# Values and split probabilities of the first seven local attention units, one slot later in each group

## The chip, the cores and the metric

One core of a Trainium2 chip runs the whole layer. The metric is the device time of one execution in microseconds (us); several executions are timed, and one is profiled. The profile shows TensorE (PE, with its weight loads as PEld), VectorE (DVE), ScalarE (ACT), GpSimd (POOL), the DMA queues that SyncE (SP) and ScalarE issue, and the waits between them.

## The reference

One residual layer: a normalised input goes through one wide projection, whose columns feed three groups of heads, and their gated outputs through one output projection.

```python
def reference(...):
    h = rmsnorm(x, ln_gain)
    q_a, k_a, v_a, g_a, b_c, c_c, x_c, g_c, q_m, g_m = split(h @ w_in)
    o_a = swa_sink_attention(q_a, k_a, v_a, ...)   # 16 heads of 64, chunks of 64 queries, 128 keys
    o_c = short_gated_conv(b_c, c_c, x_c, conv_w)  # 3 taps
    o_m = memory_cross_attention(q_m, mem_h, ...)  # 4 heads of 128, 256 memory tokens
    mixed = concat([silu(g_a) * o_a, silu(g_c) * o_c, silu(g_m) * o_m])
    return x + mixed @ w_out
```

There are 2048 tokens and 2048 channels. The sliding-window attention is banded: a chunk of 64 queries sees its own and the previous chunk, with a relative bias and a learned sink in the softmax.

## The kernel before

**Dense work.** Each float32 product is made of three matmuls: both factors are split into a rounded high part and the low part that is left, and high x high, high x low and low x high are summed. ScalarE rounds (`w_hi`, line 855), GpSimd subtracts (`w_lo`, line 730), TensorE multiplies (lines 1750 to 1752).

**Groups and slots.** After 16 slots for the memory tokens the projection runs over four groups of 512 tokens. A group has 52 slots: 4 for the keys and values, then 8 each for the blocks QA0, QA1, QM, C, X and B. A slot is 24 matmuls of 512 columns, for which SP loads one piece of weights, ScalarE makes the high and GpSimd the low part. All engines run their instructions strictly in the order in which the program lists them, and all list them by slot: each has a loop over the 52 slots and looks up in tables what else belongs to a slot. Then follow 224 slots of gates and output projection, which the change doesn't touch.

**Units.** The attention runs between the slots, in 24 units a group (`UNIT_AT`): local units A (head half a, chunk c) and memory units M. Units 0 to 7 are the eight chunks of the first half; their scores are made at the end of slots 17, 19, ..., 31. The second half's follow in slots 33, 35, ..., 47, the memory units' in slots 34, 36, ..., 48. A local unit goes through:

- scores: 8 small matmuls behind the slot's dense ones (`scores`, line 1896);
- softmax on VectorE, with the exponentials on ScalarE, and a turn of the probabilities into `blocks_t` (line 1507), which waits until the values of unit u-2 are made;
- the move: SP copies `blocks_t` to `probs_t` by four DMAs. It stands at position s+6 of SP's order, ahead of the weights of that slot;
- the split: ScalarE rounds `probs_t` to `pt_hi` (`probs_high`, line 1050), VectorE subtracts to `pt_lo` (`probs_low`, line 1431). Both stand in the slot that `SPLIT_AT` gives;
- values: two matmuls, lines 1924 and 1925, at the end of the slot that `VALUES_AT` gives. If the slot has scores as well, values go first;
- in the same slot ScalarE copies the low half of the result out (`attention_out`, line 1065) and VectorE adds the high half (`attention_sum`, line 1443).

The order within a slot matters. ScalarE: high part of weights two slots ahead, `attention_out`, `probs_high`, then DMA issues, then the exponentials. VectorE: `attention_sum`, `probs_low`, softmax and turn, then the query work (`query_means`, line 1396; `scale_queries`, line 1409; `turn_queries`, line 1425), which stands in slots 12 to 30 by tables of its own.

```python
if s in VALUES_AT and UNIT[VALUES_AT[s]][0] == "A":
    attention_sum(g, VALUES_AT[s])
if s in SPLIT_AT:
    probs_low(g, SPLIT_AT[s])
if s in SCORES_AT:
    softmax(g, SCORES_AT[s])
    turn_probs(g, SCORES_AT[s])
```

GpSimd makes the low parts of the weights, roots for the normalisations (line 737) and sums of weights (lines 757 to 763).

Of the kernel before, what the change touches and what calls it, by code (L numbers as in the profile page):

```python
# [81 lines left out]
UNIT = [UNIT_AT[s] for s in UNIT_SLOTS]  # L82
# [4 lines left out]
FIRST_OF = {0: 0, 1: UNIT.index(("A", 1, 0)), 2: UNIT.index(("M", 0, 0))}  # L87
SCORES_AT = {s: u for u, s in enumerate(UNIT_SLOTS)}
MOVE_POS = {GROUP_SLOTS * g + s + 6: (g, u) for g in range(GROUPS) for s, u in SCORES_AT.items()}
SPLIT_AT = {s + 2: u for s, u in SCORES_AT.items() if UNIT[u][0] == "A"}  # L90
VALUES_AT = {s + 3: u for s, u in SCORES_AT.items()}
CONV_FIRST_AT = 44
CONV_UNIT = {45: 0, 47: 1}
CONV_AT = {49: 2, 50: 3}
# [98 lines left out]
def program(nc, x, mem, ln_gain, w_in, q_norm_a, k_norm_a, sinks, conv_w, mem_ln_gain, w_mem_kv,  # L193
# [5 lines left out]
    with ctx:  # L199
# [638 lines left out]
        def _(act):  # L838
# [11 lines left out]
            def high(slot_mod, count, early_slot=False):  # L850
                act.wait_ge(raw_in[slot_mod], (count - slot_mod) * 4 + 16)
                for half in range(2):
                    if not early_slot:
                        act.wait_ge(half_used, 2 * (count - 2) + half + 1)
                    nc.scalar.activation(w_hi[:, 2 * (slot_mod % 2) + half, :],  # L855
                                         raw[:, slot_mod, HALF * half:HALF * half + HALF],
                                         ACT.Copy).then_inc(hi_ready, 1)
# [185 lines left out]
            def probs_high(g, u):  # L1043
                U = g * UNITS + u
                act.wait_ge(moved[u % 2], g * 768 + (u // 2) * 64 + 64)
                if LOCAL[u]:
                    act.wait_ge(valued, g * UNITS + LOCAL.index(LOCAL[u] - 1) + 2)
                else:
                    act.wait_ge(valued, g * UNITS + 1)
                nc.scalar.activation(pt_hi[:, :], probs_t[:, u % 2, :, :].rearrange("p a q -> p (a q)"),  # L1050
                                     ACT.Copy).then_inc(pt_high, 1)

            def attention_out(g, u):
                U = g * UNITS + u
                act.wait_ge(valued, U + 2)
                kind, a, c = UNIT[u]
                if kind == "M":
                    to = ungated[:, 12 + 2 * c:14 + 2 * c, :].rearrange(
                        "p b (t i q) -> p b t i q", t=TT, i=4)[:, :, :, a, :]
                    nc.scalar.activation(to, ps_o[:, 0:256].rearrange("p (h t q) -> p h t q", h=2, t=TT),  # L1060
                                         ACT.Copy).then_inc(o_ready, 1)
                else:
                    o = ps_o[:, :].rearrange("p (b h e q) -> p h b e q", b=4, h=2, e=2)
                    for h in range(2):
                        cp = nc.scalar.activation(
                            ungated[64 * h:64 * h + 64, 4 * a:4 * a + 4, CHUNK * c:CHUNK * c + CHUNK
                                    ].rearrange("p b (e q) -> p b e q", e=2),
                            o[64:128, h], ACT.Copy)
                    cp.then_inc(o_low, 1)
# [70 lines left out]
            for g in range(GROUPS):  # L1140
                base = g * GROUP_SLOTS + MEM_SLOTS
                last = g == GROUPS - 1
                for s in range(GROUP_SLOTS):
# [13 lines left out]
                    high((s + 2) % 4, base + s + 2)  # L1157
                    if s in VALUES_AT:
                        attention_out(g, VALUES_AT[s])
                    if s in SPLIT_AT:  # L1160
                        probs_high(g, SPLIT_AT[s])
                    if s in T_STORE_AT:
# [111 lines left out]
        def _(dve):  # L1274
# [84 lines left out]
            def keys_in(g):  # L1359

                dve.wait_ge(k_turned, g + 3)
                nc.vector.tensor_copy(keys[:, :, 0:CHUNK],
                                      keys[:, :, TOK:TOK + CHUNK]).then_inc(k_ready, 1)
                dve.wait_ge(k_ready, g * 2 + 1)
                for a in range(A_KV):
                    for half in range(2):
                        last = nc.vector.tensor_scalar(
                            keys[64 * half:64 * half + 64, a, CHUNK:],
                            ps_t[64 * a:64 * a + 64, :], key_gain[64 * a:64 * a + 64, 0:1], None,
                            ALU.mult)  # L1370
                last.then_inc(k_ready, 1)
# [57 lines left out]
            def probs_low(g, u):  # L1429
                dve.wait_ge(pt_high, g * LOCAL_UNITS + LOCAL[u] + 1)  # L1430
                nc.vector.tensor_tensor(pt_lo[:, :],
                                        probs_t[:, u % 2, :, :].rearrange("p a q -> p (a q)"),
                                        pt_hi[:, :].bitcast(F32), ALU.subtract).then_inc(probs_t_ready, 1)

            def attention_sum(g, u):

                dve.wait_ge(o_low, g * LOCAL_UNITS + LOCAL[u] + 1)
                a, c = UNIT[u][1:]
                hi = ps_o[0:64, :].rearrange("p (b h e q) -> p h b e q", b=4, h=2, e=2)
                for h in range(2):  # L1440
                    o = ungated[64 * h:64 * h + 64, 4 * a:4 * a + 4, CHUNK * c:CHUNK * c + CHUNK
                                ].rearrange("p b (e q) -> p b e q", e=2)
                    last = nc.vector.tensor_tensor(o, hi[:, h], o, ALU.add)
                last.then_inc(o_ready, 1)
# [237 lines left out]
            for g in range(GROUPS):  # L1682
                base = g * GROUP_SLOTS + MEM_SLOTS
                last = g == GROUPS - 1
                for s in range(GROUP_SLOTS):
# [10 lines left out]
                    if s == K_TURN_SLOT:  # L1696
                        keys_in(g)
# [5 lines that stand above are left out]
# [37 lines left out]
        def _(pe):  # L1740
# [20 lines left out]
            def feature_slot(s, par, count, uses):  # L1761

                edge_slot = s == 0 or s == SB_SLOTS - 1
                pe.wait_ge(lo_ready, 2 * count + (2 if edge_slot else 1))
                for h, kk, b in in_order(1, 4, edge_slot):
                    if s == 0 and h == 0:
                        pe.wait_ge(bank_free[b], uses)
                    if not edge_slot and h == 1 and b == 0:
                        pe.wait_ge(lo_ready, 2 * count + 2)
                    k, c = 2 * s + h, P * b  # L1770
                    last = split_product(
                        acc[b][:, :], (w_hi[:, 2 * par + h, c:c + P], w_lo[:, 2 * par + h, c:c + P]),
                        (h_hi[:, k, :], h_lo[:, k, :]), k == 0, k == KT - 1)
                    if s == SB_SLOTS - 1 and h == 1 and b < 3:
                        last.then_inc(dense_done, 1)
                    if b == 3:
                        last.then_inc(half_used, 1)
# [124 lines left out]
            def values(g, u):  # L1902
                U = g * UNITS + u
                kind, a, c = UNIT[u]
                if kind == "M":
                    pe.wait_ge(moved[u % 2], g * 768 + (u // 2) * 64 + 64)
                else:
                    pe.wait_ge(probs_t_ready, g * LOCAL_UNITS + LOCAL[u] + 2)
                pe.wait_ge(o_ready, U + 1)
                if kind == "M":  # L1910
                    turned_probs = probs_t[:, u % 2, :, :].rearrange("p i (b a) -> p b i a", b=4)
                    for h in range(2):
                        head = 2 * c + h
                        for m in range(2):
                            last = nc.tensor.matmul(ps_o[:, P * h:P * h + P],
                                                    mem_v[:, m, P * head:P * head + P],
                                                    turned_probs[:, 2 * h + m],
                                                    start=(m == 0), stop=(m == 1))
                else:
                    if LOCAL[u] == 0:  # L1920
                        pe.wait_ge(v_ready, g + 1)

                    v = vals[:, c, a].rearrange("p b c -> p (b c)")
                    nc.tensor.matmul(ps_o[:, :], v, pt_hi[:, :], start=True, stop=False)
                    last = nc.tensor.matmul(ps_o[:, :], v, pt_lo[:, :], start=False, stop=True)
                last.then_inc(valued, 1)
# [41 lines left out]
            for g in range(GROUPS):  # L1968
                base = g * GROUP_SLOTS + MEM_SLOTS
                at = 0  # L1970
                for j, name in enumerate(BLOCKS):
                    uses = g * USES + MEM_USES + j
                    for s in range(KV_SLOTS if name == "KV" else SB_SLOTS):
# [6 lines left out]
                        else:  # L1980
                            feature_slot(s, at % 2, base + at, uses)
                        if at in VALUES_AT:
                            values(g, VALUES_AT[at])
                        if at in SCORES_AT:
# [43 lines left out]
```

## Time and profile before

| | us |
|---|---|
| median of 3 runs (2702.12 to 2705.3) | 2703.84 |
| the profiled execution | 2702.28 |
| its span, first to last instruction | 2700.3 |
| TensorE busy in the span | 2598.1 (96%) |
| VectorE busy | 1818.4 (67%) |
| ScalarE busy | 1260.5 (47%) |
| GpSimd busy | 1794.3 (66%) |

The profile shows one execution. Matmuls overlap in the pipeline: one is drawn 0.39 us long though the next starts 0.23 us after it. In lists in order of time, the bracket at the end of a row is the time that the engine sat idle ahead of it and what ended that.

### The profile page before, as it was taken

What the parts mean: (1) busy time and instruction counts of PE and PEld (TensorE: products, weight loads), DVE (VectorE), ACT (ScalarE), POOL (GpSimd) and SP (SyncE); (2) the same over time, 40 slices, a digit from 0 to 9 for tenths busy, and PEclk for the clock granted to TensorE, in tenths of its full rate; (3) what the DMA queues carried; (4) which work ended last, traced back from release to release, by engine and by line L of the source; (5) the groups of instructions that cost most, each with busy time, mean ns of one, the idle gap of its engine ahead of it and who ended that gap; (6) DMA issues with size and microseconds to landing.
All of it is one profiled execution on the core that took longest, in us unless ns stands there. A gap on an engine that the chain in (4) does not pass through costs nothing.

```text
span 2700.3 us, 33800 instructions
## 1 busy us (share of the span) xinstructions
PE 2598.1 (96%) x12092; PEld 2130.5 (79%) x12092; DVE 1818.4 (67%) x2220; ACT 1260.5 (47%) x2661; POOL 1794.3 (66%) x1238
## 2 busy tenths in 40 slices
PE   8999999999989999899999999999999999999999
PEld 6877788777877778777788888878888888878887
DVE  4446675566755666565668775878687785788677
ACT  6444453444444544444454454444444444444443
POOL 6576556866577665677654676777667576676666
PEclk9999999999999999999999999999999999999999
DMA  8575756767567665675667544345555444334533
GB/s 256 179 253 191 234 155 210 271 204 225 154 208 258 216 220 165 203 244 189 227 202 224 192 149 132 95 144 166 190 172 177 127 135 147 93 109 145 173 123 137
DMA packets 323850, 492.25 MB, mean 182 GB/s; under 512 B 17942, under 2 KB 134756, under 8 KB 317540
## 3 DMA queue, kind: packets, MB, share of 16 engines
q1 hardware_dynamic: 209076, 299.25, 36.4%
q10 hardware_dynamic: 114608, 190.85, 20.6%
q8 instruction: 96, 1.57, 0.2%
q14 instruction: 70, 0.57, 0.1%
HBM read 367.61 MB, written 97.25 MB: 172 GB/s over the span
## 4 chain that ended last, share of the span: by engine, by line
PE 54%; DVE 20%; issue 7%; ACT 6%; POOL 5%; DMA 4%; SPq 2%; ACTq 0%; DVEq 0%
PE acc L1750 6%; PE acc L1752 6%; PE acc L1751 6%; PE acc L1822 6%; PE acc L1824 6%; PE acc L1826 6%; DMA probs_t<-blocks_t 3%; DVE a_lo L1639 3%; POOL w_lo L730 2%; SPq L605 2%; DVE s_sum L1634 2%; ACT probs L1039 2%; DVE blocks_t L1507 1%; PE ps_s L1822 1%; PE ps_o L1826 1%
## 5 line engine op out<-in xcount | busy, mean ns | idle before, releaser
L730 POOL TENSOR_TENSOR w_lo<-raw,w_hi 128x512 fp32r<-128x512 f32 x896 | 1271.7, 1434 | 824.4 <-ACT w_hi L855 821.0
L855 ACT ACTIVATE w_hi<-raw 128x512 fp32r<-128x512 f32 x896 | 547.5, 628 | 770.5 <-PE ps_o L1826 259.0
L1750 PE MATMUL acc<-w_hi,h_hi 128*128 128x512 f32 (+1 forms) x1024 | 379.8, 371 | 40.9 <-POOL w_lo L730 19.4
L1751 PE MATMUL acc<-w_lo,h_hi 128*128 128x512 f32 (+1 forms) x1024 | 374.4, 366 | 0.0
L1752 PE MATMUL acc<-w_hi,h_lo 128*128 128x512 f32 (+1 forms) x1024 | 374.1, 365 | 0.0
L1750 PE MATMUL acc<-h_hi,w_hi 128*128 128x512 f32 x768 | 312.7, 407 | 14.0 <-ACT ungated L1014 5.7
L1752 PE MATMUL acc<-h_hi,w_lo 128*128 128x512 f32 x768 | 300.9, 392 | 0.0
L1751 PE MATMUL acc<-h_lo,w_hi 128*128 128x512 f32 x768 | 300.7, 392 | 0.0
L1750 PEld LDWEIGHTS acc<-w_hi,h_hi 128*128 128x128 f32 x1024 | 196.0, 191 | 81.9 <-POOL w_lo L730 28.2
L1639 DVE TENSOR_TENSOR a_lo<-s_sum,a_hi 128x512 fp32r<-128x512 f32 x192 | 225.0, 1206 | 37.3 <-ACT a_hi L1137 33.7
L1752 PEld LDWEIGHTS acc<-w_hi,h_lo 128*128 128x128 f32 x1024 | 196.0, 191 | 30.7
L1751 PEld LDWEIGHTS acc<-w_lo,h_hi 128*128 128x128 f32 x1024 | 196.3, 192 | 28.5
L1137 ACT ACTIVATE a_hi<-s_sum 128x512 fp32r<-128x512 f32 x192 | 117.2, 628 | 146.3 <-DVE s_sum L1634 145.9
L1750 PEld LDWEIGHTS acc<-h_hi,w_hi 128*128 128x128 f32 x768 | 144.9, 189 | 51.4 <-POOL w_lo L730 12.3
L1822 PE MATMUL acc<-w_hi,a_hi 128*128 128x512 f32 x448 | 175.7, 392 | 6.3 <-DVE a_lo L1639 6.1
L1822 PE MATMUL acc<-a_hi,w_hi 128*128 128x512 f32 x448 | 175.0, 391 | 1.6 <-DVE a_lo L1639 1.4
L1826 PE MATMUL acc<-w_hi,a_lo 128*128 128x512 f32 x448 | 175.1, 391 | 0.0
L1824 PE MATMUL acc<-w_lo,a_hi 128*128 128x512 f32 x448 | 175.0, 391 | 0.0
L1826 PE MATMUL acc<-a_hi,w_lo 128*128 128x512 f32 x448 | 174.4, 389 | 0.0
L1824 PE MATMUL acc<-a_lo,w_hi 128*128 128x512 f32 x448 | 174.3, 389 | 0.0
L1752 PEld LDWEIGHTS acc<-h_hi,w_lo 128*128 128x128 f32 x768 | 144.7, 188 | 31.7
L1751 PEld LDWEIGHTS acc<-h_lo,w_hi 128*128 128x128 f32 x768 | 145.1, 189 | 28.9
(276 smaller groups left out, 5461.4 us busy)
## 6 DMA issues: line engine op xcount, KB each, us to landing
raw<-in_w_in SPq DMA_DIRECT2D x256, 512.0 KB, 4.2
raw<-w_sums SPq DMA_DIRECT2D x128, 512.0 KB, 3.7
w_sums<-stage ACTq DMA_DIRECT2D x32, 1024.0 KB, 5.4
probs_t<-blocks_t SPq DMA_DIRECT2D x384, 64.0 KB, 2.2
raw<-in_w_out SPq DMA_DIRECT2D x48, 512.0 KB, 3.7
stage<-in_w_in ACTq DMA_DIRECT2D x32, 512.0 KB, 4.9
h_rows<-early ACTq DMA_DIRECT2D x16, 1024.0 KB, 7.2
half_rows<-ungated ACTq DMA_DIRECT2D x16, 1024.0 KB, 7.7
```

The costliest lines, as they stand in the source:

```text
L605: sp.dma_start(probs_t[:, u % 2, i, :], blocks_t[32 * i:32 * i + 32, u % 2, :, :]).then_inc(moved[u % 2], 16)
L730: nc.gpsimd.tensor_tensor(w_lo[:, at, :], raw[:, slot_mod, HALF * half:HALF * half + HALF], w_hi[:, at, :].bitcast(F32), ALU.subtract).the ...
L855: nc.scalar.activation(w_hi[:, 2 * (slot_mod % 2) + half, :], raw[:, slot_mod, HALF * half:HALF * half + HALF], ACT.Copy).then_inc(hi_read ...
L1039: e = nc.scalar.activation(s, s, ACT.Exp, bias=shift[:, p:p + 1], accum_out=total[:, p:p + 1])
L1137: nc.scalar.activation(in_32s(a_parts(j, h)[0]), a_source(j, h), ACT.Copy).then_inc(a_hi_ready, 1)
L1639: nc.vector.tensor_tensor(in_32s(lo), a_source(j, h), in_32s(hi.bitcast(F32)), ALU.subtract).then_inc(a_lo_ready, 1)
L1750: nc.tensor.matmul(dst, st[0], mv[0], start=first, stop=False)
L1751: nc.tensor.matmul(dst, st[0], mv[1], start=False, stop=False)
L1752: return nc.tensor.matmul(dst, st[1], mv[0], start=False, stop=last)
L1822: nc.tensor.matmul(banks[t][:, :], st[0], mv[0], start=first, stop=False, skip_group_check=True)
L1824: nc.tensor.matmul(banks[t][:, :], st[0], mv[1], start=False, stop=False, skip_group_check=True)
L1826: last = nc.tensor.matmul(banks[t][:, :], st[1], mv[0], start=False, stop=s == 3 and h == 1, skip_group_check=True)
```

## The change

Two tables get a term that is 1 for the units ahead of the last chunk of the first half, units 0 to 6, and 0 for all others:

```diff
-SPLIT_AT = {s + 2: u for s, u in SCORES_AT.items() if UNIT[u][0] == "A"}
-VALUES_AT = {s + 3: u for s, u in SCORES_AT.items()}
+LATE_UNITS = UNIT.index(("A", 0, 7))
+SPLIT_AT = {s + 2 + (u < LATE_UNITS): u for s, u in SCORES_AT.items() if UNIT[u][0] == "A"}
+VALUES_AT = {s + 3 + (u < LATE_UNITS): u for s, u in SCORES_AT.items()}
```

Units 0 to 6 (scores in slots 17 to 29) had their split in slots 19 to 31 and their values in slots 20 to 32. Now the split is in slots 20 to 32 and the values in slots 21 to 33. Unit 7 stays: split in slot 33, values in slot 34. So in slots 21 to 33 TensorE makes the values of one unit and then the scores of the unit two further on; ScalarE and VectorE follow with their parts.

## Rows read from the trace of the kernel before

**Rows 1.** Waits of TensorE, whole span: total us, times, longest.
```profile
PE ps_o L1924 <- DVE pt_lo L1431: 18.9, 14, 3.0
PE acc L1750 <- DVE ungated L1563: 18.8, 3, 7.1
PE acc L1750 <- ACT ungated L1014: 5.7, 4, 1.6
```

**Rows 2.** The same in slots 17 (then 23) to 36 of each group in turn.
```profile
PE ps_o L1924 <- DVE pt_lo L1431: 4.4, 4, 2.4
PE acc L1750 <- POOL w_lo L730: 1.2, 4, 0.4
...
PE ps_o L1924 <- DVE pt_lo L1431: 5.8, 3, 3.0
...
PE ps_o L1924 <- DVE pt_lo L1431: 4.3, 3, 2.4
...
PE ps_o L1924 <- DVE pt_lo L1431: 3.1, 3, 2.4
```

**Rows 3.** Chain that ended last, third group: start us, us, what.
```profile
957.78 0.64 ACT pt_hi L1050
...
974.91 6.20 DMA q_rows<-ungated
```

**Rows 4.** TensorE in order of time, third group: start us, us, instruction.
```profile
897.75 0.39 PE L1750 MATMUL acc<-w_hi,h_hi 128*128 128x512 f32 x1
...
909.95 0.39 PE L1750 MATMUL acc<-w_hi,h_hi 128*128 128x512 f32 x1
...
947.90 0.50 PE L1924 MATMUL ps_o<-pt_hi,vals 128*128 128x512 f32 x1 [1.17 <-DVE pt_lo L1431]
```

**Rows 5.** VectorE in order of time, slots 27 to 32 of the third group.
```profile
947.76 0.42 DVE L1470 TENSOR_TENSOR probs<-ps_s,bias 128x256 f32<-128x256 f32 x1
...
949.47 0.17 DVE L1488 TENSOR_TENSOR sink_in<-sink,shift 128x4 f32<-128x4 f32 x1
...
952.58 1.10 DVE L1507 STREAM_TRANSPOSE blocks_t<-probs 128x512 f32<-128x512 f32 x1
953.61 0.80 DVE L1443 TENSOR_TENSOR ungated<-ps_o,ungated 64x256 f32<-64x256 f32 x2
954.44 2.29 DVE L1396 TENSOR_REDUCE q_sq<-ungated 128x16 f32<-128x2048 f32 x1
...
959.06 0.42 DVE L1470 TENSOR_TENSOR probs<-ps_s,bias 128x256 f32<-128x256 f32 x1
...
961.22 1.21 DVE L1488 TENSOR_TENSOR sink_in<-sink,shift 128x4 f32<-128x4 f32 x1
...
967.78 2.25 DVE L1409 TENSOR_TENSOR early<-early,q_scale 128x2048 f32<-128x2048 f32 x1
...
970.82 4.06 DVE L1425 STREAM_TRANSPOSE ungated<-early 128x512 f32<-128x512 f32 x4
```

**Rows 6.** ScalarE in order of time, slots 27 to 29 of the third group.
```profile
941.39 1.92 ACT L1008 ACTIVATE ungated<-early 128x2048 f32<-128x2048 f32 x1 [0.19 <-ACT early L1003]
...
952.48 0.77 ACT L1065 ACTIVATE ungated<-ps_o 64x256 f32<-64x256 f32 x2
...
954.14 0.63 ACT L855 ACTIVATE w_hi<-raw 128x512 fp32r<-128x512 f32 x1 [0.23 <-PE acc L1752]
```

**Rows 7.** GpSimd in order of time, the third group.
```profile
957.02 2.90 POOL L737 TENSOR_TENSOR q_scale<-q_mean,minus_half 128x16 f32<-128x16 f32 x1 [2.07 <-DVE q_mean L1400]
959.88 2.53 POOL L730 TENSOR_TENSOR w_lo<-raw,w_hi 128x512 fp32r<-128x512 f32 x2
```

**Rows 8.** Windows behind long waits: busy us (instructions), then PEclk, the granted clock's share, DMA.
```profile
599.70:606.40 6.70, 6.63 (x23) 5.36 (x24) 4.64 (x13) 4.18 (x14) 2.53 (x2) 0.75 0.46 152
1323.30:1326.60 3.30, 3.30 (x9) 2.61 (x8) 1.35 (x6) 2.58 (x11) 0.23 (x1) 0.50 0.99 294
```

**Rows 9.** Window from slot 36 to 51 of the first group.
```profile
301.90:413.90 112.00, 109.47 (x534) 90.31 (x535) 81.57 (x130) 59.92 (x174) 68.72 (x50) 1.00 0.67 196
```

## The prediction

> **What bounds the kernel now.** I read the page first: TensorE is the engine that the end hangs on, so what counts is where TensorE waits. The view of its waits over the whole span [rows 1] has the one that this change can touch: 18.9 us in 14 waits of the first values matmul (line 1924) for `pt_lo`, at most 3.0 us each. I then asked for the same view in the stretch of each group from slot 17 to slot 36, where the local units of the first head half run: 4.4, 5.8, 4.3 and 3.1 us in 13 waits, 17.6 us in all [rows 2]. The reader is to see that these waits recur in each group and that nothing else there is as long. In time order they sit at the values of units 3, 4, 6 and 7 (slots 26, 28, 32 and 34); the one at unit 4 of the third group is shown [rows 4].
>
> The chain that ended last [rows 3] and VectorE in order of time [rows 5] say why. In slot s (odd) VectorE first makes the low part of unit u-1 and then does the softmax of unit u. So low part, softmax, turn, move by DMA, high part and next low part are one ring. Unstretched it takes 11.3 us: bias add to bias add is 959.06 - 947.76 [rows 5], of which softmax and turn are 5.92 (947.76 to 953.68) and the move with its issue 4.1 (953.68 to 957.78, [rows 3]). Two slots without a wait take TensorE 909.95 - 897.75 = 12.20 us [rows 4]. The ring fits only while nothing else is in it. In the pass that begins at 959.06 the softmax takes 8.7 us (to 967.78, the next instruction's start), the query scaling 2.25, a sum of about 0.8 and four query transposes 4.06 us follow: 959.06 to 974.88 is 15.8 us [rows 5], and TensorE pays the difference.
>
> **What a wait costs.** Idle time is counted from the drawn end of the matmul before, 0.39 us behind its start, where the next would have started after 0.23; so each wait, as that of 1.17 us [rows 4], costs 0.16 more than it shows. 13 waits: 17.6 + 13 x 0.16 = 19.7 us.
>
> **The change, part by part.** It adds and removes no instruction. Units 0 to 6 get their high and low parts in even slots s+3 and their values at the end of odd slots s+4, right ahead of the scores of unit u+2; unit 7 keeps slots 33 and 34. TensorE's own work is therefore taken at nothing; values directly followed by scores are not in the trace, and a break between the two kinds of matmul is worth at most the 0.16 above, so 28 units bound this by 4.5 us either way. No queue of SP's or GpSimd's is reordered: the move stays at position s+6 of SP's queue and only its release changes.
>
> What moves on VectorE: in an odd slot the sum of unit u-2 stands ahead of the softmax of unit u, and the low part goes behind it into the next slot. The softmax no longer waits for a DMA; it waits for TensorE's values of the same slot and for ScalarE's copy out. With E the end of an odd slot's dense part: values two matmuls, 0.45; ScalarE rounds one half of weights at E, 0.63, and copies out, 0.77 [rows 6], to E+1.45; sum 0.80 to E+2.25; softmax and turn 5.92 to E+8.2 [rows 5]. Before, the softmax of unit 6 ended at 967.8 [rows 5], 13.6 us behind its slot's end at 954.14 [rows 6]. The even slot ends at E+6.6, the high part at E+8.0, the low part at E+8.9, and the values want it at E+12.2: 3.3 us in hand. The move (4.1 us, done by E+12.3) is wanted only in the third slot after, near E+18: it has 5 us. Other VectorE work that lies between low part and next sum is covered up to 13.65 - 8.9 = 4.7 us; beyond that it delays the next softmax.
>
> I walked this through slots 27 to 34, where the most other work lies, with 0 at the end of slot 27's dense part.
> - Slot 27: ScalarE empties the query block and squares it (1.92, [rows 6]), so the copy out ends at 4.6, the sum at 5.4, the softmax at 11.3, the low part of unit 4 at 12.0 to 12.6. Slot 29 ends at 12.5. Wait 0.1.
> - Slots 28, 29: query squares are summed (2.29, [rows 5]), the sum of unit 4 ends at 15.4. The softmax is between 5.92 and 8.7 us; I take 7.5, because its first small operations now fall beside GpSimd's 2.90 us root and not under its low parts [rows 7]. It ends at 22.9, the query scaling at 25.1, the low part of unit 5 at 25.8. Slot 31 ends at 24.65. Wait 1.15 (bounds: none, and 2.5).
> - Slots 30, 31: transposes 4.06 to 29.8, sum 30.6, softmax of unit 7 36.5, low part of unit 6 37.2. Slot 33 ends at 38.0. No wait (bound 2.1 with 8.7).
> - Unit 7: SP holds its move behind the reload of the queries, which waits 6.20 us for the store that starts at the end of the transposes [rows 3]: 29.8 + 6.2 = 36.0, no later than the turn. Even with a 6 us move the low part is there at 43.9, and slot 34 ends at 44.6. No wait.
>
> So 19.7 us go and 4 x 1.25 = 5.0 come back in slots 29 and 31.
>
> Three smaller terms. (1) From slot 23 on TensorE also waits shortly for weights' low parts, 12 times, 3.3 us shown in the four groups, 1.2 of it in the first [rows 2]. ScalarE holds the next weights behind an exponential that now comes some 4 us earlier; the wait at the block's edge, slot 28, stays. I take 3 (bounds 0 and 3.3 + 12 x 0.16 = 5.2). (2) Slot 36 waits for ScalarE's copy of the C block, 4 times, 5.7 us [rows 1], because the softmax of unit 8 starts late behind unit 7's low part; by the walk it starts 0.9 us earlier. I take 1.5 (bounds 0 and 6.3). (3) In the stretch after the longest wait TensorE's granted clock is 0.75 over 6.7 us, and after one in the last group 0.50 over 3.3 us [rows 8], that is 1.2 for 2.4 GHz; at full clock 1.7 + 1.65 us would go. The 2.4 us waits of the first and third group show no such stretch, so I take 2 (bounds 0 and 3.3).
>
> Sum: 19.7 - 5.0 + 3 + 1.5 + 2 = 21.2 us. The profiled execution took 2702.28 us (2700.3 span and 2.0 around it), so 2681.1; the median of the runs is 1.56 above it: 2682.6, forecast **2682**.
>
> **A rule that speaks against it.** On VectorE the same small add (`sink_in`) takes 0.17 and 1.21 us; the long one, at 961.22, ends at 962.43, within 0.02 us of GpSimd's low parts that began at 959.88 [rows 5, 7], and this is where 5.92 becomes 8.7. The Trainium skill, page SBUF — State Buffer, section "Who interferes with whom", says that a VectorE instruction with two SBUF inputs and a GpSimd instruction that reads SBUF exclude each other, the later one waiting the whole instruction. By that rule, the trace agrees, and the sum would be near the second rival's if every moved softmax met GpSimd.
>
> **The rivals.**
> 1. Nothing is left at values in slots 29 and 31, and all smaller terms come in full: 19.7 + 5.2 + 6.3 + 3.3 = 34.5, so about 2669. For it: 3.3 us in hand at the plain slots. Against: slots 29 to 31 hold 2.25 + 4.06 us of query work.
> 2. The stall only changes place. If the softmaxes of units 5, 6 and 7 each take 8.7 us, waits are 3.0 in slot 29, 2.5 in slot 31 and 2.1 in slot 33: 7.6 a group, 30 us, less the 19.7 and the 3: 2711 with nothing else, 2702 if only the units 6 and 7 are hit (4.6 a group, 18.4; the terms (2) and (3) gone). For it: the stretched softmax [rows 5]. Against: before, units 5 and 7 took 5.9 us, and GpSimd's next work again starts only when the exponentials are done.
> 3. Slower: VectorE's ring through TensorE. Each softmax now waits for values of its own slot, so low part 0.7, values 0.5, copy out 1.4, sum 0.8, softmax, and next low part are a ring of 9.3 us with 5.92. It decides from 12.2 us: 8.7 and 2 us of query work that is not covered make 14.2, 2 us for each of 28 units, 56, less 22.7: about 2737. For it: each part is in the trace. Against: query work stands in seven of the twelve slots from 20 to 31, but only that of 29 and 30 exceeds its cover in the walk, and two extremes would have to meet in every pair.
> 4. Given back: VectorE keeps TensorE waiting at three group ends, up to 7.1 us [rows 1], and a TensorE that comes earlier might wait longer there: about 2700. Against: the stretch of slots 36 to 51 takes 112.0 us in every group ([rows 9], one window of four), though the waits before it differ by 2.7 us [rows 2].
>
> **How the numbers follow.** A measurement of this kernel tells about 0.2%, 5.4 us, from no change. Forecast, 2674 to 2692: 0.60. Rival 1: 0.13. A gain of 5.4 to 12 us, by part of rival 2 or 4: 0.11. Within 5.4 us (the rest of 2 and 4): 0.11. Slower (2 in full, 3): 0.05. Faster is 0.60 + 0.13 + 0.11 = 0.84. The range leaves out under 0.2: the slower cases, most of the unchanged ones, and what lies below 2671; 2671 to 2699.
>
> **What would show it.** In the changed profile: TensorE's waits for `pt_lo` fall from 18.9 to about 5 us, in slots 29 and 31; softmax ends some 8 to 9 us behind the dense end of slots 21 to 25; ScalarE's wait for the moved probabilities (not the values) shrinks; the stretch of slots 17 to 35 takes about 121 us, that of 36 to 51 112 or a little less. Wrong if `pt_lo` waits of the same sum appear at odd slots, if the waits for weights' low parts grow, or if the group ends grow by what was won.

## The result and the profile after

The changed kernel takes 2684.4 us (median of 4 executions, 2684.2 to 2690.0) against 2704.6 of the kernel before on the same chip: a ratio of 0.9931, with a 95% interval of 0.9914 to 0.9948. The forecast was 2682 and its range 2671 to 2699. The profiled execution took 2684.32 us with a span of 2682.5, 17.8 less than before. In the rows below, every line number behind line 89 is one higher than before: `pt_lo` is made in L1432, the values are L1925, the dense matmuls L1751 to L1753. (In experiments 6 and 7 they are one to three lines further down again.)

The waits of TensorE in the whole span, changed kernel (total us, times, longest), answer to [rows 1]:

```profile
PE acc L1751 <- POOL w_lo L731: 20.3, 18, 2.2
PE acc L1751 <- DVE ungated L1564: 18.6, 3, 7.2
PE ps_o L1925 <- DVE pt_lo L1432: 10.6, 5, 2.2
```

and the same view in slots 17 to 36 of the third group answers to [rows 2]:

```profile
PE ps_o L1925 <- DVE pt_lo L1432: 2.2, 1, 2.2
PE acc L1751 <- POOL w_lo L731: 1.0, 1, 1.0
PE acc L1751 <- ACT ungated L1015: 0.8, 1, 0.8
```

The waits for `pt_lo` went from 13 to 4 in these stretches. Each group has one left, of 2.2 us, always at the values of unit 5 in slot 31. (The fifth of the whole span belongs to the second head half, in slot 50 of the last group, and was there before.) The waits for weights' low parts were 24.8 us in 30 before; in slots 21 to 36 none is left. The wait at slot 36 for ScalarE's copy of the C block was 5.7 us in 4 and is now 0.8 us, in the third group alone.

Windows of the changed kernel: slots 17 to 35 of the four groups, then slots 36 to 51 of the first, which answers to [rows 9] (length, then busy us of PE, PEld, DVE, ACT, POOL, granted clock, DMA):

```profile
177.00:298.20 121.20, 118.74 (x556) 94.66 (x556) 76.49 (x125) 56.82 (x158) 85.05 (x56) 0.99 0.68 218
521.90:643.50 121.60, 118.78 (x557) 94.88 (x557) 74.15 (x125) 57.05 (x158) 84.89 (x56) 0.99 0.67 217
864.10:985.60 121.50, 118.59 (x556) 94.79 (x556) 75.04 (x125) 56.65 (x158) 84.92 (x56) 0.99 0.68 217
1205.80:1326.80 121.00, 118.72 (x557) 94.73 (x557) 74.84 (x125) 56.82 (x158) 85.09 (x56) 0.99 0.65 210
298.20:410.20 112.00, 109.50 (x534) 89.97 (x532) 79.65 (x128) 59.22 (x174) 68.57 (x50) 1.00 0.67 196
```

The same four stretches took 126.1, 127.7, 126.2 and 125.6 us before, so 505.6 became 485.3: 20.3 us less in slots 17 to 35, as much as the medians differ (20.2). Slots 36 to 51 take 112.0 us as before.

What is left in slot 31 can be read on three engines. TensorE in order of time, changed kernel, third group:

```profile
954.07 0.39 PE L1753 MATMUL acc<-h_hi,w_lo 128*128 128x512 f32 x1
956.66 0.50 PE L1925 MATMUL ps_o<-pt_hi,vals 128*128 128x512 f32 x1 [2.21 <-DVE pt_lo L1432]
957.00 0.40 PE L1926 MATMUL ps_o<-pt_lo,vals 128*128 128x512 f32 x1
...
958.48 0.79 PE L1751 MATMUL acc<-h_hi,w_hi 128*128 128x512 f32 x1
```

VectorE in the same stretch, from the softmax of unit 6 to the low part of unit 5:

```profile
945.10 0.42 DVE L1471 TENSOR_TENSOR probs<-ps_s,bias 128x256 f32<-128x256 f32 x1
...
948.78 1.03 DVE L1493 TENSOR_TENSOR denom<-total,sink_exp 128x4 f32<-128x4 f32 x1 [1.81 <-ACT probs L1040]
...
950.06 1.54 DVE L1499 TENSOR_TENSOR probs<-probs,inverse 128x512 f32<-128x512 f32 x1
951.64 1.12 DVE L1508 STREAM_TRANSPOSE blocks_t<-probs 128x512 f32<-128x512 f32 x1
952.68 2.25 DVE L1410 TENSOR_TENSOR early<-early,q_scale 128x2048 f32<-128x2048 f32 x1
954.85 1.76 DVE L1432 TENSOR_TENSOR pt_lo<-probs_t,pt_hi 128x512 fp32r<-128x512 f32 x1
```

GpSimd in the same stretch:

```profile
947.26 2.53 POOL L731 TENSOR_TENSOR w_lo<-raw,w_hi 128x512 fp32r<-128x512 f32 x2
...
952.72 5.04 POOL L731 TENSOR_TENSOR w_lo<-raw,w_hi 128x512 fp32r<-128x512 f32 x2
```

VectorE's query scaling (from 952.68) and its `pt_lo` overlap GpSimd's two low parts (from 952.72). The low parts take 5.04 us instead of 2.53, and `pt_lo` takes 1.76 instead of the 0.66 that it takes in experiment 6, where it begins 0.06 us ahead of GpSimd's low parts. By their own durations the four instructions come to 2.25 + 0.66 + 2.53 = 5.44 us; from the first begin to the last end they took 957.76 - 952.68 = 5.08. They ran nearly one behind another. The Trainium skill, page SBUF — State Buffer, section "Who interferes with whom", states that a VectorE instruction with two SBUF inputs contends with a GpSimd instruction that reads SBUF, and that the one that comes second is held until the first is done; here the trace agrees, 5.08 us of 5.44. Two more instructions of VectorE are stretched just before: the small add at 948.78 takes 1.03 us instead of the 0.16 of other units, the multiply at 950.06 takes 1.54 instead of 0.69. With `pt_lo` that is 2.8 us that GpSimd adds to VectorE's list.

Windows of the changed kernel right behind that wait, one for each group, answer to [rows 8]:

```profile
269.00:278.00 9.00, 7.97 (x32) 6.14 (x33) 7.47 (x12) 2.10 (x10) 7.15 (x6) 0.81 0.63 221
615.00:622.00 7.00, 6.75 (x27) 5.21 (x28) 6.69 (x12) 0.89 (x4) 6.36 (x5) 0.76 0.58 203
956.50:962.00 5.50, 5.34 (x21) 4.08 (x22) 5.46 (x9) 0.76 (x2) 5.42 (x5) 0.69 0.47 144
1298.00:1304.00 6.00, 5.53 (x22) 4.05 (x23) 5.92 (x10) 0.76 (x2) 5.92 (x5) 0.72 0.48 150
```

Behind each of the four waits TensorE's granted clock falls for a time to the lower of its two levels, 1.2 for 2.4 GHz: the matmul at 958.48 is drawn 0.79 us long instead of 0.39. The loss is the length of the window by the missing share, 9.0 x 0.19, 7.0 x 0.24, 5.5 x 0.31 and 6.0 x 0.28, each 1.7 us, 6.8 in all. Before, it was 1.7 + 1.65 [rows 8].

### The profile page after: what moved, and what is told of

Same layout as the page of the kernel before. It is cut to its first block, busy times and chain, and to the rows that moved or that the text cites. A ratio compares the mean times of both kernels' runs of the same rounds, so it can differ in the third digit from the quotient of the medians.

```text
span 2682.5 us, 33800 instructions
## 1 busy us (share of the span) xinstructions
PE 2595.3 (97%) x12092; PEld 2133.3 (80%) x12092; DVE 1819.1 (68%) x2220; ACT 1261.1 (47%) x2661; POOL 1801.6 (67%) x1238
## 4 chain that ended last, share of the span: by engine, by line
PE 65%; DVE 16%; issue 6%; POOL 5%; ACT 4%; DMA 2%; ACTq 1%; SPq 0%; DVEq 0%
PE acc L1751 10%; PE acc L1752 9%; PE acc L1753 9%; PE acc L1823 6%; PE acc L1827 6%; PE acc L1825 6%; DVE a_lo L1640 3%; POOL w_lo L731 2%; DVE s_sum L1635 2%; PE ps_s L1823 1%; PE ps_o L1827 1%; PE ps_s L1825 1%; PE ps_t L1823 1%; PE ps_t L1825 1%; PE ps_z L1825 1%
## 5 line engine op out<-in xcount | busy, mean ns | idle before, releaser
L731 POOL TENSOR_TENSOR w_lo<-raw,w_hi 128x512 fp32r<-128x512 f32 x896 | 1285.3, 1449 | 803.1 <-ACT w_hi L856 799.8
L1751 PE MATMUL acc<-w_hi,h_hi 128*128 128x512 f32 (+1 forms) x1024 | 379.1, 370 | 38.1 <-DVE ungated L1564 18.6
L1753 PE MATMUL acc<-w_hi,h_lo 128*128 128x512 f32 (+1 forms) x1024 | 373.9, 365 | 0.0
L1751 PE MATMUL acc<-h_hi,w_hi 128*128 128x512 f32 x768 | 313.3, 408 | 7.1 <-DVE early L1557 5.2
L1753 PE MATMUL acc<-h_hi,w_lo 128*128 128x512 f32 x768 | 300.9, 392 | 0.0
L1751 PEld LDWEIGHTS acc<-w_hi,h_hi 128*128 128x128 f32 x1024 | 196.0, 191 | 77.3 <-POOL w_lo L731 23.3
L1753 PEld LDWEIGHTS acc<-w_hi,h_lo 128*128 128x128 f32 x1024 | 195.9, 191 | 30.5
L1751 PEld LDWEIGHTS acc<-h_hi,w_hi 128*128 128x128 f32 x768 | 145.3, 189 | 43.1 <-POOL w_lo L731 8.3
L1753 PEld LDWEIGHTS acc<-h_hi,w_lo 128*128 128x128 f32 x768 | 145.2, 189 | 31.7
```

What stands on the lines that cost most here:

```text
L731: nc.gpsimd.tensor_tensor(w_lo[:, at, :], raw[:, slot_mod, HALF * half:HALF * half + HALF], w_hi[:, at, :].bitcast(F32), ALU.subtract).the ...
L1751: nc.tensor.matmul(dst, st[0], mv[0], start=first, stop=False)
L1753: return nc.tensor.matmul(dst, st[1], mv[0], start=False, stop=last)
```

## The experiments

**Theory.** TensorE paid for a ring: low part, softmax, turn, move and high part of the next unit. The change takes the move out of it, and what is left is VectorE's query work at slots 28 to 31, stretched by GpSimd. **Rivals:** later values alone would do (TensorE simply asks later), a whole turn of lead for a few units would do, or the waits left have another cause than query work and GpSimd.

**1. Values later, split not.** The low part stands ahead of the next softmax again, as before.

```diff
-SPLIT_AT = {s + 2 + (u < LATE_UNITS): u for s, u in SCORES_AT.items() if UNIT[u][0] == "A"}
+SPLIT_AT = {s + 2: u for s, u in SCORES_AT.items() if UNIT[u][0] == "A"}
```

> Values of units 0 to 6 four slots behind their scores, the split stays at two, so VectorE still makes the low part of unit u-1 ahead of the softmax of unit u. Theory (the ring low part, softmax, move, high part, low part is what fell behind): the ring is as long as before and only its due dates move; what it falls behind in slots 23 to 32 is no longer paid at slots 26, 28 and 32 but adds up until unit 7, whose date (slot 34) has not moved. TensorE's waits for pt_lo then sit at slot 34, 3 to 6 us in each group, 12 to 22 us in all; time within 6 us of the kernel before, 2698 to 2706. Rival (the values were simply due too early, and the order on VectorE doesn't matter): the waits go as in the changed kernel, time 2680 to 2690.

Measured: 2700.5 us (10 executions), ratio 0.9988 (0.9978 to 0.9998). TensorE's waits and then ScalarE's for the moved probabilities, this kernel:

```profile
PE acc L1751 <- POOL w_lo L731: 30.0, 31, 2.7
...
PE ps_o L1925 <- DVE pt_lo L1432: 11.8, 5, 3.1
```
```profile
ACT pt_hi L1051 <- DMA probs_t<-blocks_t: 112.3, 37, 7.1
```

VectorE in order of time, this kernel, third group, slot 27:

```profile
930.68 0.69 DVE L1432 TENSOR_TENSOR pt_lo<-probs_t,pt_hi 128x512 fp32r<-128x512 f32 x1 [2.04 <-ACT pt_hi L1051]
931.29 0.42 DVE L1471 TENSOR_TENSOR probs<-ps_s,bias 128x256 f32<-128x256 f32 x1
```

The ring is as long as it was: ScalarE waits 112.3 us for moved probabilities (110.2 before, 27.6 in the changed kernel, where 15 waits are left of 37), and VectorE still sits idle for 2.04 us ahead of a low part with the softmax queued behind it. Later values only postpone the stall: the waits at units 3, 4 and 6 are gone, and unit 7, whose values did not move, has one of 1.9 to 3.1 us in each group, 10.2 us in all, where 12 to 22 were expected. Weights' low parts are waited for 5.2 us longer (24.8 to 30.0), which fits exponentials that still come late. So the order on VectorE, the split, carries the change, and the later values by themselves do not. (A later split without later values was not run.)

**2. Only the first three units late.**

```diff
-LATE_UNITS = UNIT.index(("A", 0, 7))
+LATE_UNITS = 3
```

> Only units 0, 1 and 2 are moved; none of them had a wait before. Theory: the ring starts at unit 3 and not at unit 0, so it enters slot 25 about 3.5 us less late in each group; of the 19.7 us of waits at units 3 to 7 some 10 to 15 go, and part of the short waits for weights' low parts; time 2686 to 2696. Rival (each unit's wait is its own and only that unit's extra slot removes it): the waits at units 3 to 7 stay, 17 to 20 us, time 2700 to 2707.

Measured: 2694.2 us (6 executions), ratio 0.9966 (0.9954 to 0.9977); TensorE's row in the same view is 

```profile
PE ps_o L1925 <- DVE pt_lo L1432: 13.7, 10, 2.4
```

The time is as the theory has it, but the wait is not: without the one of slot 50 some 6 of 19.7 us went, where 10 to 15 were expected; the rest of the gain came from the weights' low parts (22.1 us in 22). ScalarE in order of time, this kernel, third group, slot 27, and two more engines say where the lead of the first three units went:

```profile
937.34 1.91 ACT L1009 ACTIVATE ungated<-early 128x2048 f32<-128x2048 f32 x1 [0.19 <-ACT early L1004]
939.16 1.13 ACT L856 ACTIVATE w_hi<-raw 128x512 fp32r<-128x512 f32 x2
940.64 0.63 ACT L1051 ACTIVATE pt_hi<-probs_t 128x512 fp32r<-128x512 f32 x1 [0.35 <-DMA probs_t<-blocks_t]
```

SP's move of unit 4 and VectorE's low part behind it:

```profile
933.80 2.50 SPq L606 DMA_DIRECT2D probs_t<-blocks_t  x4
```
```profile
941.30 1.63 DVE L1432 TENSOR_TENSOR pt_lo<-probs_t,pt_hi 128x512 fp32r<-128x512 f32 x1 [6.79 <-ACT pt_hi L1051]
```

Three things meet there. The move of unit 4 takes 6.8 us from its first issue to the high part, where that of unit 5 takes 4.1 (948.80 to 952.87). ScalarE, which empties the query block and squares it, is free only 0.35 us before the move lands, so an earlier move would gain no more than that. And `pt_lo` takes 1.63 us beside GpSimd's low parts (from 939.85). In this group TensorE still waits 0.16 us for unit 4, so no lead is left behind it, and the wait at unit 6 is 2.37 us, as before. The lead of the first three units does not last to unit 6.

**3. GpSimd's sums shrunk.** Four of GpSimd's adds work on one column, for one piece of weights in each group (slots 29 and 30); the sums of that piece are left out.

```diff
-                b11, b12, b21, b22 = (stage[:, c, :] for c in range(4))
+                b11, b12, b21, b22 = (stage[:, c, 0:1] if n == 4 else stage[:, c, :] for c in range(4))
```

> The changed kernel, with GpSimd's four sums of the fifth piece of weights in each group (slots 29 and 30) done on one column in place of 512; the sums of weights are then left out for that piece. Theory (the 2.2 us wait left in slot 31 is there because VectorE's multiply and pt_lo, with both inputs in SBUF, are held by GpSimd, 0.69 to 1.54 and 0.65 to 1.76 us): the wait at slot 31 falls from 2.2 us shown to 0.8 or less, the half-speed stretch behind it goes in most groups, time 2672 to 2679. Rival (VectorE's own query work, 2.25 us of scaling ahead of pt_lo, is enough): the wait stays at 1.5 us or more, time 2680 to 2685.

Measured: 2676.7 us (4 executions), ratio 0.9901 (0.9886 to 0.9916). The wait in slot 31 fell from 2.2 to 1.4 us shown in each group, between the two expectations; low clock was left in the last group alone. VectorE and then GpSimd in order of time, this kernel, third group:

```profile
942.71 1.05 DVE L1493 TENSOR_TENSOR denom<-total,sink_exp 128x4 f32<-128x4 f32 x1 [1.81 <-ACT probs L1040]
...
944.00 1.81 DVE L1499 TENSOR_TENSOR probs<-probs,inverse 128x512 f32<-128x512 f32 x1
...
946.90 2.24 DVE L1410 TENSOR_TENSOR early<-early,q_scale 128x2048 f32<-128x2048 f32 x1
949.07 0.68 DVE L1432 TENSOR_TENSOR pt_lo<-probs_t,pt_hi 128x512 fp32r<-128x512 f32 x1
```
```profile
943.70 0.18 POOL L758 TENSOR_TENSOR stage<-stage 128x1 f32<-128x1 f32 x1
...
943.98 2.99 POOL L731 TENSOR_TENSOR w_lo<-raw,w_hi 128x512 fp32r<-128x512 f32 x2
946.93 2.26 POOL L762 TENSOR_TENSOR stage<-stage 128x1 f32<-128x1 f32 x1
```

Here `pt_lo` is back at 0.68 us, but the softmax's multiply now meets GpSimd's low parts and takes 1.81 us, and the small add ahead of it still takes 1.05. What GpSimd adds to VectorE's list fell from 2.8 to 2.0 us, and the wait fell by the same 0.8. So GpSimd accounts for at least 0.8 us of the wait; as the 2.0 us that remain are more than the 1.4 us of wait, this run does not show that the rest is the query work, and the theory's "0.8 or less" was too hopeful. Experiments 4 and 6 take the query scaling out of the way and leave none and 0.5 us of the wait: it takes both causes.

**4. Query scaling one slot later**, behind `pt_lo` of unit 5 and not ahead of it.

```diff
-SCALE_AT = {12: ((0, 0),), 13: ((0, 1),), 22: ((1, 0), (1, 1)), 29: ((2, 0),)}
+SCALE_AT = {12: ((0, 0),), 13: ((0, 1),), 22: ((1, 0), (1, 1)), 30: ((2, 0),)}
```

> The changed kernel, with the scaling of the memory queries in slot 30, behind pt_lo of unit 5 in place of ahead of it. Theory: pt_lo starts 2.1 us earlier, and the wait at slot 31 goes (under 0.4 us shown) with the half-speed stretch behind it; VectorE's work in slot 30 is the same, so at most 1.5 us a group come up at slots 33 or 34; time 2670 to 2680. Rival (GpSimd's lock decides, whichever VectorE operation comes first): pt_lo is stretched as much and the wait stays over 1.2 us, time 2680 to 2686.

Measured: 2686.1 us (4 executions), ratio 0.9935 (0.9921 to 0.9950): no better than the changed kernel, where 2670 to 2680 was expected. The wait in slot 31 is gone, as the theory has it, and `pt_lo` there takes 0.66 us. But 2.1 to 3.3 us in each group came back in slots 33 and 34. The chain that ended last, this kernel, third group (start, us, what):

```profile
954.43 3.31 DVE early L1410
...
961.83 6.57 DMA q_rows<-ungated
...
968.42 0.37 SPq L619
...
971.95 5.08 DMA probs_t<-blocks_t
...
977.71 0.70 DVE pt_lo L1432
...
978.46 0.50 PE ps_o L1925
```

The transposes end later; the queries' store ends 6.57 us behind them, SP's reload waits for it, and the move of unit 7's probabilities stands behind the reload in SP's queue. That is the place that the prediction named for unit 7 and found free by a small margin; here the margin is used up.

**5. The changed kernel again**, with the next two on another chip.

> The changed kernel once more, beside the two versions that follow: 2683 to 2690, ratio 0.992 to 0.995.

Measured: 2683.7 us (5 executions, 2682.5 to 2684.7) against 2703.9, ratio 0.9926 (0.9914 to 0.9937). Each group has the same wait of 2.2 us in slot 31. Windows behind it, second and third group:

```profile
609.00:619.00 10.00, 7.79 (x39) 5.88 (x38) 9.92 (x12) 1.39 (x3) 9.92 (x7) 1.00 0.44 139
952.00:962.00 10.00, 7.82 (x32) 5.74 (x31) 9.67 (x13) 1.54 (x5) 9.32 (x6) 0.83 0.52 168
```

The second group stayed at full clock and the three others did not. It waits 1.2 us in slot 36 for ScalarE's copy; of the others the third does, 1.1 us. Over this run, the first one of the changed kernel and experiments 3 and 6, each of four groups, eight groups have the low clock and two of them wait in slot 36 (0.8 and 1.1 us, both third groups); of the eight without it, seven wait, 1.1 to 1.6 us. Experiments 1 and 4 have their long wait in slot 34: the four groups with low clock behind it have no wait in slot 36, the four without have one of 1.6 us each. So two terms of the prediction hang together for the most part. The copy comes at a time of its own: its first quarter ends 27.6 to 29.2 us behind the values of unit 5 in all four groups of this run, at either clock. From the values of unit 5 to those of unit 7 TensorE takes 19.1 us in the second group and 20.7 in the third. A TensorE that loses these 1.6 us reaches slot 36 later and mostly finds the copy there.

**6. Query scaling beside the exponential** of unit 6's softmax, where VectorE is idle for 1.8 us.

```diff
-SCALE_AT = {12: ((0, 0),), 13: ((0, 1),), 22: ((1, 0), (1, 1)), 29: ((2, 0),)}
+SCALE_AT = {12: ((0, 0),), 13: ((0, 1),), 22: ((1, 0), (1, 1))}
+SCALE_UNIT = {29: (2, 0)}
...
+                if s in SCALE_UNIT:
+                    scale_queries(g, *SCALE_UNIT[s])
```

> The changed kernel, with the scaling of the memory queries (2.25 us on VectorE) inside the softmax of unit 6, while VectorE waits 1.8 us for ScalarE's exponentials, in place of behind it. Theory (what is left at slot 31 is VectorE's queue in slots 29 and 30, made longer by GpSimd): pt_lo of unit 5 comes about 1.8 us earlier, the wait at slot 31 falls from 2.4 us to 0.3 to 1.2, the query transposes end earlier and not later, so nothing comes up at slot 34, and the half-speed stretch goes in most groups: 2671 to 2680. Rival (GpSimd's weights hold the scaling there, and the softmax gets as much longer): wait 2 us or more, 2682 to 2688.

Measured: 2679.8 us (4 executions, 2677.9 to 2680.7), ratio 0.9910 (0.9897 to 0.9923). VectorE and GpSimd in order of time, then TensorE's waits, this kernel:

```profile
945.66 3.37 DVE L1411 TENSOR_TENSOR early<-early,q_scale 128x2048 f32<-128x2048 f32 x1 [0.36 <-POOL q_scale L739]
...
953.02 0.66 DVE L1433 TENSOR_TENSOR pt_lo<-probs_t,pt_hi 128x512 fp32r<-128x512 f32 x1
```
```profile
953.08 2.99 POOL L732 TENSOR_TENSOR w_lo<-raw,w_hi 128x512 fp32r<-128x512 f32 x2
```
```profile
PE acc L1754 <- ACT ungated L1016: 6.0, 4, 1.6
PE ps_o L1928 <- DVE pt_lo L1433: 5.8, 8, 1.7
```

The scaling takes 3.37 us beside GpSimd's low parts but fills an idle stretch, and `pt_lo` has its 0.66 us. The wait in slot 31 is 0.5 us in the third group (953.73) and no low clock follows it. As experiment 5 has it, a TensorE that is not slowed in slot 32 meets the copy in slot 36 again: 6.0 us in four waits instead of 0.8. "Nothing at slot 34" was wrong: 0.4 to 1.0 us stand there in three of the groups.

**7. Half of the transposes beside the next exponential as well**, on top of 6.

```diff
-Q_TURN_AT = {12: (0, 0, 2), 13: (0, 2, 4), 24: (1, 2, 4), 30: (2, 0, 4)}
-Q_TURN_UNIT = {23: (1, 0, 2)}
+Q_TURN_AT = {12: (0, 0, 2), 13: (0, 2, 4), 24: (1, 2, 4), 30: (2, 0, 2)}
+Q_TURN_UNIT = {23: (1, 0, 2), 31: (2, 2, 4)}
-Q_LOAD_AT = {20: 0, 31: 1, 37: 2}
+Q_LOAD_AT = {20: 0, 31: 1, 38: 2}
```

> As the one before, and two of the four query transposes of slot 30 moved into the softmax of unit 7 in the same way; the reload of these queries stands one position later in SP's order, behind the move of unit 7. Theory: the wait at slot 31 as in the one before (the transposes stand behind pt_lo of unit 5), but the sum of unit 5 and the softmax of unit 7 begin 2 us earlier, unit 8's softmax with them, and the waits at slots 34 to 36 (0 to 1 us a group) go: 2669 to 2679, 0 to 4 us under the one before. Rival (the transposes were covered anyway, and the later store of the queries delays the memory units): 0 to 5 us over the one before.

Measured: 2680.8 us (6 executions, 2677.3 to 2685.4), ratio 0.9918 (0.9905 to 0.9931). TensorE's waits, this kernel:

```profile
PE ps_t L1894 <- DMA early<-q_rows: 6.6, 4, 2.0
...
PE ps_o L1928 <- DVE pt_lo L1433: 3.0, 5, 1.0
```

`pt_lo` hardly stalls any more, and in its place the memory units' scores of slot 34 wait for the later reload of their queries, 6.6 us, which is the rival's mechanism. Nothing is won over experiment 6.

Experiments 6 and 7 were meant to beat both kernels. All four executions of 6 lie below all five of the changed kernel on the same chip, by 4 us in the medians; that is under 0.2%, and the intervals of the two ratios overlap.

## Why the prediction was right, and where its terms were off

The mechanism and the size of the whole were right: 20.2 us measured, 21.2 forecast, and the stretch of slots 17 to 35, for which it named about 121 us, takes 121.0 to 121.6. That the sum came so near is in part luck: its terms were off by 3.4 to 5.5 us in both directions, and only two of these errors hang together. By terms, idle time again with 0.16 us for each wait:

| term | forecast | measured | from |
|---|---|---|---|
| `pt_lo` waits gone, less those left | 19.7 - 5.0 = 14.7 | 19.7 - 4 x 2.37 = 10.2 | four waits of 2.21 |
| (1) weights' low parts | 3 | 6.4 | 24.8 in 30 to 20.3 in 18: 4.5 + 12 x 0.16 |
| (2) copy at slot 36 | 1.5 | 5.3 | 6.3 to 0.8 + 0.16 |
| (3) clock | 2 | -3.5 | 3.3 lost before, 6.8 after |
| sum | 21.2 | 18.4 | |

The stretches give 20.3, so 1.9 us are in none of these terms. About 1.0 of it is the price of a wait, which the prediction put at 0.16 us more than it shows: behind a wait the next matmul also starts 0.34 us after the first (956.66, 957.00) and not 0.23, so it is 0.27, and there are nine `pt_lo` waits fewer. The rest stays open. The span fell by only 17.8: in this pair of profiles the rest of the execution took 2.5 us longer, 1.2 of it ahead of slot 17 of the first group and 1.1 in slots 0 to 16 of the three other groups (111.7, 108.6 and 108.2 us against 109.0, 109.4 and 109.0).

- **The ring through the DMA** was the cause. Experiment 1 shows it from the other side: later values without the later split are worth 3.4 us. TensorE's own work was rightly taken at nothing: two slots without a wait take 12.21 us (894.32 to 906.53, third group), 12.20 before.
- **The residual wait** is the term that was mis-sized, in slot 31. The walk took 7.5 us for the softmax of unit 6 and 0.7 for `pt_lo`, and found a wait of 1.15. They took 7.66 (945.10 to 952.76) and 1.76: 0.16 + 1.06 more, which is the 2.37 measured, 2.21 shown. The rule on VectorE and GpSimd had been weighed for the softmax alone; it struck the low part. Slots 29 and 33 (no more than 0.1 us and none) came out as walked, and so did unit 7: in the one group at full clock (experiment 5) its low part ends 0.6 us before its values, 0.7 by the walk.
- **Term (1)** came in full: from slot 23 on all 12 waits are gone, 3.3 + 12 x 0.16 = 5.2 us, its upper bound, and with them those at slot 28 that it expected to stay. That exponentials that come earlier free ScalarE for the weights fits this, but was not tested by itself. The other 1.2 us lie in slots 17 to 20 and are not shown to be the change's: the waits at slot 20 are 2.0 us before, 0.9 in this run and 1.6 in the repeat of the same kernel.
- **Terms (2) and (3)** were off by 3.8 and 5.5 us on opposite sides and not by chance: experiments 1 and 4 to 6 show that a group mostly pays either the low clock in slot 32 or the copy in slot 36. They should have been one term.
- **Rival 2** (the stall changes place) happened in small: one wait of 2.2 us in each group, by GpSimd as it said, but on the low part more than on the softmax (7.66 us and not 8.7), and in one slot and not three. Its smaller case has a slip: 19.7 + 3 - 18.4 gives about 2699.5; the 2702 follows only if the 3 us of term (1) are not won either. **Rival 1** did not come, for the same wait. **Rival 3** is refuted: no wait at the plain slots, so the ring through TensorE fits. It is near at unit 2, whose low part ends 0.1 to 0.7 us before its values, against 3.1 to 3.3 us at unit 3. **Rival 4** is refuted: VectorE's three waits at group ends are 18.6 us (18.8 before), and slots 36 to 51 take 112.0 us. One of these waits is 7.2 us and two are 5.5 and 5.9, as before one is 7.1 and two are 5.9; that it is now the first and not the second is not shown to be the change's.

What stays open: why equal waits are followed by low clock in one group and not in the next. Before, it was so behind the 3.0 us wait and one of those of 2.4 us, but not behind two others of 2.4 [rows 8]; behind waits of 2.2 us it was four of four in one execution and three of four in another.

## What to carry to other kernels

Where one engine has a product to finish and a longer job to start, and the product depends on a DMA of the last round, put the job first: the wait for the DMA then falls under the job and not ahead of it. Walk such a change with the durations that instructions take beside their new neighbours; the short instruction that is moved is stretched as much as the long one. And look for terms that share a resource in time: here a delay in one slot was the cover of the next wait, so two errors cancelled.

## What the runs showed of the hardware

An add of one column on GpSimd, 0.18 us by itself (experiment 3, L758), took 2.26 us when it began 0.03 us behind VectorE's scaling of 2.24 us: it was held for the whole of it, so making an instruction small does not make it cheap beside a long one of the other engine. And which engine pays is set by which begins first: in experiment 6 the multiply of unit 5's probabilities began at 937.81, 0.16 us ahead of GpSimd's two low parts, and took 0.69 us while these took 3.42 instead of 2.53; the next multiply, begun 0.30 us behind an add of GpSimd's, took 1.53.
